# Standing both transposes of a pair together, with their copies one step later, in the second block's two attentions

## The chip, the cores and the metric

One Trainium2 chip, one of its NeuronCores. The metric is the device time of one execution of the whole program in microseconds. The kernel before was run three times: 1111.94 us is the median, 1110.14 us the lowest and 1112.78 us the highest.

## The reference, cut to what matters

Two transformer-like blocks run one after the other over 256 tokens of width 1024, all in float32. The change touches two attentions of the second block, one in its layer "ab" (a dense attention of 256 tokens and 256 context tokens) and one in its layer "cd" (an attention over a neighbourhood and the context, which with 256 tokens is over all 512 keys, with a bias added to the scores).

```python
def dense_attn(q, k, v):                      # layer ab, 8 heads of 64, 2 key heads
    ...
    s = jnp.einsum('bqkgd,bskd->bkgqs', qg, k).astype(jnp.float32) * (dh ** -0.5)
    p = jax.nn.softmax(s, axis=-1).astype(v.dtype)
    o = jnp.einsum('bkgqs,bskd->bqkgd', p, v)
...
def neighborhood_attn(q, k, v, kc, vc, rpb):  # layer cd, 8 heads of 64
    ...
    p = jax.nn.softmax(jnp.concatenate([s_win, s_ctx], axis=-1), axis=-1).astype(v.dtype)
    ...
    o = jnp.einsum('bhrqkw,brkwhd->brqhd', p_win, vb) + jnp.einsum('bhrqc,bchd->brqhd', p_ctx, vc)
```

Each attention is followed by a product with `silu(z)`, an output projection and the residual.

## The kernel before

The program is written engine by engine: each stage is a block in which TensorE (PE), VectorE (DVE), ScalarE (ACT), GpSimd (POOL) and SyncE have a fixed list of instructions each, and semaphores stand between them. No scheduler moves anything; an engine works off its list in the order in which the Python loops write it, and a wait holds up all that stands behind it on that engine. A stage ends when all its engines are through.

Both attentions are cut into **units**: 128 queries of one head against their keys, so that a unit's scores fill one bank of 128 x 512. Layer cd has 16 units (`attend_turned`, from line 1262), layer ab has 24 (`attend_by_feature`, from line 1416; 16 with 512 keys and 8 that hold two halves of 256 keys). A unit goes through these steps:

1. scores on PE (lines 1288 and 1459), written for two units at once, a **pair**, into banks `S + u % 4`;
2. the row maximum on DVE (lines 1355 and 1358, or 1505), and in layer cd the bias with it;
3. the exponential with its row sum on ACT (lines 1397 and 1565) into one of four tiles `probs` (`HELD` is 4);
4. one over the sum on DVE (lines 1363 and 1513), and the product with it, in place: on DVE (lines 1368 and 1519), in layer ab for two units in three on POOL (line 1549);
5. the transpose on PE, `turn(u)`, four 128 x 128 pieces into bank `T + u % 2` (lines 1297 and 1468);
6. the copy of that bank to SBUF on ACT, `copy_turned(u)`, into one of `TURNED` tiles `probsT` (4 in layer cd, 6 in layer ab; lines 1407 and 1574);
7. the product with the values on PE, `values(u)`, again for two units at once (lines 1313 and 1482): units u and u + 1 in layer cd, u and u + 2 in layer ab.

All engines count in steps `i`. In both functions `TURN = 3`: at step `i` PE turns unit `i - 3`, and ACT, after the exponential of unit `i`, copies unit `i - 3`. PE writes the scores of the next pair at odd steps. In layer cd it writes the values of a pair at odd steps as well, `VALUES = 5` steps behind, so the values of units 4 and 5 stand in step 9. In layer ab they stand in even steps, ahead of the transpose, eight or nine steps behind.

Four waits matter here. `turn(u)` waits until unit u is scaled and until the copy of unit u - 2 is done, which frees its bank. `values` waits for the copies of its units. `scores(i)` waits for the exponential of unit i - 3. And the exponential of unit u, whose tile of `probs` was unit u - 4's, waits until that unit has been transposed:

```python
if i >= HELD:
    act.wait_ge(probs_turned, i - HELD + 1)
```

ACT and DVE have work of other kinds between these steps: in layer cd, `finish_scalar` casts the gated outputs (line 2944 at step 3, line 2936 at steps 10, 14 and 18); in layer ab the rest of the convolution branch is worked off one piece a step (`aside`, `aside_scalar`), and the splitting of the next weights (`split_hi`, `split_lo`) closes ACT's and DVE's lists.

Of the kernel before, what the change touches and what calls it, by code (L numbers as in the profile page):

```python
# [130 lines left out]
def build_program(nc, dram, out):  # L131
    plan, first, first_part = slab_plan()
    with ExitStack() as ctx:
# [204 lines left out]
        def keep_busy(bank, n):  # L338


            for _ in range(n):
                nc.tensor.matmul(banks[:, bank, 0:P], ident[:], ident[:], start=True, stop=True)
# [919 lines left out]
        def attend_turned(units, buffers, finish_vector, finish_scalar):  # L1262
# [5 lines left out]
            n_units = len(units)  # L1268
            HELD, TURNED = probs.shape[1], probsT.shape[1]
            S, T = 0, 4  # L1270
            TURN, VALUES, SCALE = 3, 5, 2
            SUMS = 6
            with stage("scores_ready", "max_ready", "probs_ready", "scaled", "probs_turned", "turned_copied",
# [3 lines left out]
                @block.tensor  # L1277
                def _(pe):
                    def scores(i):

                        if i >= 3:
                            pe.wait_ge(probs_ready, i - 2)
                        pair = range(i, min(i + 2, n_units))
                        n_rows = len(units[i]["rows"])
                        for r in range(n_rows):
                            for u in pair:
                                qT, kT, c0, n, _, _, _ = units[u]["rows"][r]
                                mm = nc.tensor.matmul(banks[:, S + u % 4, c0:c0 + n], qT, kT, start=True, stop=True)
                                if r == n_rows - 1:
                                    mm.then_inc(scores_ready, 1)  # L1290

                    def turn(i):
                        pe.wait_ge(scaled, i + 1)
                        if i >= 2:
                            pe.wait_ge(turned_copied, i - 1)
                        for c in range(units[i]["width"] // P):
                            mm = nc.tensor.transpose(banks[:, T + i % 2, c * P:(c + 1) * P],
                                                     probs[:, i % HELD, c * P:(c + 1) * P], ident[:])
                        mm.then_inc(probs_turned, 1)

                    def values(i):
                        pair = range(i, min(i + 2, n_units))
                        pe.wait_ge(turned_copied, pair[-1] + 1)
                        if i >= 8:

                            pe.wait_ge(y_ready, i // 4 - 1)
                        n_rows = len(units[i]["rows"])
                        for r in range(n_rows):
                            n_chunks = len(units[i]["rows"][r][4])
                            for c in range(n_chunks):  # L1310
                                for u in pair:
                                    _, _, c0, _, vs, _, out = units[u]["rows"][r]
                                    mm = nc.tensor.matmul(out, vs[c], probsT[:, u % TURNED, c0 + c * P:c0 + (c + 1) * P],
                                                          start=c == 0, stop=c == n_chunks - 1)
                                    if r == n_rows - 1 and c == n_chunks - 1:
                                        mm.then_inc(values_ready, 1)

                    scores(0)
                    for i in range(n_units + VALUES + 1):
                        if i % 2 == 1 and i + 1 < n_units:  # L1320
                            scores(i + 1)
                            if i == 1:
                                keep_busy(T + 1, 8)
                        if TURN <= i < n_units + TURN:
                            turn(i - TURN)
                        if i % 2 == 1 and 0 <= i - VALUES < n_units:
                            values(i - VALUES)

                @block.vector
                def _(dve):  # L1330
# [54 lines left out]
                @block.scalar  # L1385
                def _(act):
                    def exponential(i):
                        act.wait_ge(max_ready, i + 1)
                        if i >= HELD:

                            act.wait_ge(probs_turned, i - HELD + 1)
                        if i >= SUMS:

                            act.wait_ge(scaled, i - SUMS + 1)
                        src = banks[:, S + i % 4, :]
                        for r, (_, _, c0, n, _, _, _) in enumerate(units[i]["rows"]):
                            last = nc.scalar.activation(probs[:, i % HELD, c0:c0 + n], src[:, c0:c0 + n], ACT.Exp,
                                                        scale=-1.0, bias=nmax[:, i % SUMS, r:r + 1],
                                                        accum_out=total[:, i % SUMS, r:r + 1])
                        last.then_inc(probs_ready, 1)  # L1400

                    def copy_turned(i):
                        act.wait_ge(probs_turned, i + 1)
                        if i >= TURNED:
                            act.wait_ge(values_ready, i - TURNED + 1)
                        w = units[i]["width"]
                        nc.scalar.copy(probsT[:, i % TURNED, 0:w], banks[:, T + i % 2, 0:w]).then_inc(turned_copied, 1)

                    for i in range(n_units + VALUES + 4):
                        if i < n_units:  # L1410
                            exponential(i)
                        if TURN <= i < n_units + TURN:
                            copy_turned(i - TURN)
                        finish_scalar(act, i, y_ready, high_ready)

        def attend_by_feature(units, probs, probsT, finals, gate_chunk, aside, aside_scalar, next_key):
# [5 lines left out]
            n_units = len(units)  # L1422
            HELD, TURNED = len(probs), len(probsT)
            S, T = 0, 4
            SCALE, TURN, VALUES = 2, 3, 8
# [11 lines left out]
            def values_of(u):  # L1437

                return 2 * (u // 4) + u % 2 + 1

            with stage("scores_ready", "max_ready", "probs_ready", "inverted", "scaled_vector", "scaled_pool",
# [8 lines left out]
                def _(pe):  # L1450
# [36 lines left out]
                    for i in range(n_units + VALUES + 2):  # L1487
                        if i % 2 == 1 and i + 1 < n_units:
                            scores(i + 1)
                            if i == 1:  # L1490
                                keep_busy(T + 1, 10)
                        if i >= VALUES and i % 4 == 0 and i - VALUES < n_units:
                            values(i - VALUES)
                        if i >= VALUES and i % 4 == 2 and i - VALUES < n_units:
                            values(i - VALUES - 1)
                        if TURN <= i < n_units + TURN:
                            turn(i - TURN)

                @block.vector
# [53 lines left out]
                @block.scalar  # L1553
                def _(act):
                    def exponential(i):
                        act.wait_ge(max_ready, i + 1)
                        if i >= HELD:

                            act.wait_ge(probs_turned, i - HELD + 1)
                        if i >= SUMS:  # L1560

                            act.wait_ge(inverted, i - SUMS + 1)
                        src = banks[:, S + i % 4, :]
                        for r, (_, _, c0, n, _, _) in enumerate(units[i]["rows"]):
                            last = nc.scalar.activation(probs[i % HELD][:, c0:c0 + n], src[:, c0:c0 + n], ACT.Exp,
                                                        scale=-1.0, bias=nmax[:, i % SUMS, r:r + 1],
                                                        accum_out=total[:, i % SUMS, r:r + 1])
                        last.then_inc(probs_ready, 1)

                    def copy_turned(i):  # L1570
                        act.wait_ge(probs_turned, i + 1)
                        if i >= TURNED:
                            act.wait_ge(values_ready, values_of(i - TURNED))
                        nc.scalar.copy(probsT[i % TURNED], banks[:, T + i % 2, :]).then_inc(turned_copied, 1)

                    more = aside_scalar(aside_vector, aside_done)
                    for i in range(n_units + TURN):
                        if i < n_units:
                            exponential(i)
                        if i >= TURN:  # L1580
                            copy_turned(i - TURN)
                        if i >= ASIDE:
                            advance(more, 1)
                        if i == n_units:
                            advance(more)
                            split_hi(act, next_key, 0)
                    split_hi(act, next_key, 1)
# [1847 lines left out]
```

## Time and profile before

| what | value |
|---|---|
| median of three runs | 1111.94 us (1110.14 to 1112.78) |
| the profiled execution, its own time | 1113.69 us |
| its span, first to last instruction | 1111.9 us |
| PE busy | 1072.9 us (96%), mean granted clock 0.994 of 2.4 GHz |
| DVE busy | 749.9 us (67%) |
| ACT busy | 548.9 us (49%) |
| POOL busy | 62.7 us (6%) |
| attention of layer ab | about 844 to 892 us of the span, 24 units |
| attention of layer cd | about 1050 to 1081 us of the span, 16 units |

The shares are means over stages with different limits, so what the change is worth is read from the two attentions alone. Matmuls are pipelined: a row's time covers the last of them until its result has landed, so the next group can begin before it ends, and the distance between the starts of two groups is what a group takes of PE's time. An idle time stands in brackets at the end of a row, with what ended it.

### The profile page before, as it was taken

How to read it: one execution, taken by the hardware profiler on the slowest of the kernel's cores; microseconds unless marked ns; L12 is line 12 of the kernel's file. 1: busy time of each engine (PE TensorE's matmuls, PEld its weight loads, DVE VectorE, ACT ScalarE, POOL GpSimd, SP SyncE). 2: the span in 40 equal slices, each digit the busy share in tenths (PEclk: the TensorE clock that was granted, in tenths of full speed). 3: DMA queues.
4: the chain of work that ended last, by engine and by line, in shares of the span. 5: the costliest groups of instructions: out<-in, count | busy, mean ns of one | idle time of the engine just before them, and what ended most of it. 6: DMA issues, size and time to landing. Idle time of an engine off the chain costs nothing. (4 is left out here: it accounts for less than half of the span.)

```text
span 1111.9 us, 17675 instructions
## 1 busy us (share of the span) xinstructions
PE 1072.9 (96%) x6914; PEld 921.4 (83%) x6914; DVE 749.9 (67%) x1441; ACT 548.9 (49%) x987; POOL 62.7 (6%) x79
## 2 busy tenths in 40 slices
PE   8999999999999999999999999999998899999986
PEld 7877879899887877789989998798876587989855
DVE  5765756655556566786788888789866945834475
ACT  5543845444444543864444444534546834523273
POOL 1000001000000000000000000100211301000000
PEclk9999999999999999999999999999999999999999
DMA  9768055565555558035855655773247033844100
GB/s 334 253 212 312 2 158 184 176 203 190 189 174 174 189 184 311 31 115 176 190 186 190 197 188 183 246 226 104 88 140 257 2 114 137 221 133 146 22 20 39
DMA packets 55335, 183.35 MB, mean 165 GB/s; under 512 B 21076, under 2 KB 33748, under 8 KB 35796
## 3 DMA queue, kind: packets, MB, share of 16 engines
q1 hardware_dynamic: 55252, 182.22, 49.8%
q8 instruction: 55, 0.90, 0.3%
q14 instruction: 28, 0.23, 0.1%
HBM read 179.31 MB, written 2.90 MB: 164 GB/s over the span
## 5 line engine op out<-in xcount | busy, mean ns | idle before, releaser
L237 DVE TENSOR_TENSOR w_lo<-ring,w_hi 128x1024 fp32r<-128x1024 f32 x260 | 317.2, 1223 | 196.2 <-ACT w_hi L231 193.2
L231 ACT CAST w_hi<-ring 128x1024 fp32r<-128x1024 f32 x260 | 271.8, 1053 | 322.9 <-PE banks L293 322.1
L293 PE MATMUL banks<-f_hi,w_hi 128*128 128x256 f32 x512 | 144.0, 281 | 0.5 <-DVE f_lo L415 0.5
L293 PE MATMUL banks<-f_hi,w_lo 128*128 128x256 f32 x512 | 143.8, 281 | 0.0
L293 PE MATMUL banks<-f_lo,w_hi 128*128 128x256 f32 x512 | 143.8, 281 | 0.0
L293 PE MATMUL banks<-w_hi,u_hi 128*128 128x512 f32 x256 | 100.0, 390 | 0.1
L293 PE MATMUL banks<-w_hi,u_lo 128*128 128x512 f32 x256 | 99.9, 390 | 0.0
L293 PE MATMUL banks<-w_lo,u_hi 128*128 128x512 f32 x256 | 99.9, 390 | 0.0
L293 PEld LDWEIGHTS banks<-f_hi,w_hi 128*128 128x128 f32 x512 | 96.4, 188 | 1.2 <-DVE f_lo L415 0.8
L293 PEld LDWEIGHTS banks<-f_lo,w_hi 128*128 128x128 f32 x512 | 96.5, 188 | 0.5
L293 PEld LDWEIGHTS banks<-f_hi,w_lo 128*128 128x128 f32 x512 | 96.5, 188 | 0.0
L293 PE MATMUL banks<-w_hi,h_hi 128*128 128x512 f32 (+1 forms) x192 | 72.5, 378 | 2.6 <-DVE w_lo L237 2.0
L293 PE MATMUL banks<-w_hi,h_lo 128*128 128x512 f32 (+1 forms) x192 | 72.0, 375 | 0.0
L293 PE MATMUL banks<-w_lo,h_hi 128*128 128x512 f32 (+1 forms) x192 | 72.0, 375 | 0.0
L293 PE MATMUL banks<-shared_hi,w_hi 128*128 128x256 f32 (+1 forms) x192 | 61.8, 322 | 1.5 <-DVE w_lo L237 1.5
L293 PE MATMUL banks<-shared_lo,w_hi 128*128 128x256 f32 (+1 forms) x192 | 61.2, 319 | 0.0
L293 PE MATMUL banks<-shared_hi,w_lo 128*128 128x256 f32 (+1 forms) x192 | 61.1, 318 | 0.0
L293 PEld LDWEIGHTS banks<-w_hi,u_hi 128*128 128x128 f32 x256 | 48.1, 188 | 10.8 <-DVE w_lo L237 0.9
L293 PEld LDWEIGHTS banks<-w_hi,u_lo 128*128 128x128 f32 x256 | 48.0, 188 | 10.2
L293 PEld LDWEIGHTS banks<-w_lo,u_hi 128*128 128x128 f32 x256 | 48.0, 188 | 9.5
L2974 DVE SCALAR_TENSOR_TENSOR ada_rows<-ctx_uT,ctx_w,ada_rows 128x256 f32<-128x256 f32 x120 | 52.6, 479 | 4.2
L293 PE MATMUL banks<-h_hi_cd,w_hi 128*128 128x256 f32 (+1 forms) x160 | 49.8, 311 | 0.4 <-DVE h_lo_cd L436 0.4
(405 smaller groups left out, 2200.1 us busy)
## 6 DMA issues: line engine op xcount, KB each, us to landing
ring<-in_w_up SPq DMA_DIRECT2D x32, 1024.0 KB, 5.1
ring<-in_w_down SPq DMA_DIRECT2D x32, 1024.0 KB, 5.0
ring<-in_w_in SPq DMA_DIRECT2D x23, 1024.0 KB, 5.1
ring<-in_ab_ada SPq DMA_DIRECT2D x12, 1024.0 KB, 5.1
ring<-in_cd_ada SPq DMA_DIRECT2D x12, 1024.0 KB, 5.2
ring<-in_cd_in SPq DMA_DIRECT2D x12, 1024.0 KB, 5.5
ring<-in_w_out SPq DMA_DIRECT2D x8, 1024.0 KB, 7.1
ring<-in_ab_in SPq DMA_DIRECT2D x16, 512.0 KB, 5.2
```

Source lines behind the costliest of these rows:

```text
L231: nc.scalar.copy(w_hi[:, n % PARTS, :], part_source(key, q)).then_inc(hi_ready, 1)
L237: nc.vector.tensor_tensor(w_lo[:, n % PARTS, :], part_source(key, q), w_hi[:, n % PARTS, :].bitcast(F32), ALU.subtract).then_inc(part_read ...
L293: mm = nc.tensor.matmul(dst, a, b, start=first_one and i == 0, stop=last_one and i == 2, skip_group_check=shares_bank)
L2974: ins = dve.scalar_tensor_tensor(out=to(c), in0=tap, scalar=conv_w[:, c, j:j + 1], in1=to(c), op0=ALU.mult, op1=ALU.add)
```

## The change

In both functions PE leaves odd steps without a transpose and writes both transposes of a pair in the following even step, after `values` where that step has any: at step `i` (even) units `i - 4` and `i - 3`. ACT copies unit `i - 4` in place of `i - 3` at step `i`, one step later than before. The constants, the tiles, the banks and all waits stay as they were, and no instruction is added or removed.

```diff
@@ attend_turned, PE
-                        if TURN <= i < n_units + TURN:
-                            turn(i - TURN)
                         if i % 2 == 1 and 0 <= i - VALUES < n_units:
                             values(i - VALUES)
+                        if i % 2 == 0 and TURN < i <= n_units + TURN:
+                            turn(i - TURN - 1)
+                            turn(i - TURN)
@@ attend_turned, ACT
-                        if TURN <= i < n_units + TURN:
-                            copy_turned(i - TURN)
+                        if TURN < i <= n_units + TURN:
+                            copy_turned(i - TURN - 1)
@@ attend_by_feature, PE
-                        if TURN <= i < n_units + TURN:
+                        if i % 2 == 0 and TURN < i <= n_units + TURN:
+                            turn(i - TURN - 1)
                             turn(i - TURN)
@@ attend_by_feature, ACT
-                    for i in range(n_units + TURN):
+                    for i in range(n_units + TURN + 1):
                         if i < n_units:
                             exponential(i)
-                        if i >= TURN:
-                            copy_turned(i - TURN)
+                        if i > TURN:
+                            copy_turned(i - TURN - 1)
```

How this moves the instructions of layer cd on PE, steps 3 to 9: L1288 is the scores of a pair, L1297 a transpose (x4 is one unit, x8 two), L1313 the values of a pair. Before:

```order
L1297 MATMUL banks<-ident,probs_cd_attend 128x128 x8
L1288 MATMUL banks<-kT_cd,qT_cd 128x512 x2
L1297 MATMUL banks<-ident,probs_cd_attend 128x128 x4
L1313 MATMUL banks<-probsT_cd_attend,v_rows_cd 64x128 x8
L1297 MATMUL banks<-ident,probs_cd_attend 128x128 x4
L1288 MATMUL banks<-kT_cd,qT_cd 128x512 x2
L1297 MATMUL banks<-ident,probs_cd_attend 128x128 x4
L1313 MATMUL banks<-probsT_cd_attend,v_rows_cd 64x128 x8
```

The values of a pair stand behind the transpose of the unit that follows the pair. The same stretch of PE with the change:

```order
L1297 MATMUL banks<-ident,probs_cd_attend 128x128 x8
L1288 MATMUL banks<-kT_cd,qT_cd 128x512 x2
L1313 MATMUL banks<-probsT_cd_attend,v_rows_cd 64x128 x8
L1297 MATMUL banks<-ident,probs_cd_attend 128x128 x8
L1288 MATMUL banks<-kT_cd,qT_cd 128x512 x2
L1313 MATMUL banks<-probsT_cd_attend,v_rows_cd 64x128 x8
```

Now only the scores of one pair stand between a pair's second transpose and its values, and both transposes of the next pair stand behind those values. On ACT, layer cd, from the first exponential (L1397, L1398 with the change; L1407 and L1408 are the copies of transposes, L2944 and L2946 the cast of step 3). Before:

```order
L1397 ACTIVATE probs_cd_attend,total<-banks,nmax 128x512 x4
L1407 COPY probsT_cd_attend<-banks 128x512
L2944 CAST y_hi_cd<-mixed 128x1024
L1397 ACTIVATE probs_cd_attend,total<-banks,nmax 128x512
L1407 COPY probsT_cd_attend<-banks 128x512
L1397 ACTIVATE probs_cd_attend,total<-banks,nmax 128x512
L1407 COPY probsT_cd_attend<-banks 128x512
```

With the change:

```order
L1398 ACTIVATE probs_cd_attend,total<-banks,nmax 128x512 x4
L2946 CAST y_hi_cd<-mixed 128x1024
L1398 ACTIVATE probs_cd_attend,total<-banks,nmax 128x512
L1408 COPY probsT_cd_attend<-banks 128x512
L1398 ACTIVATE probs_cd_attend,total<-banks,nmax 128x512
L1408 COPY probsT_cd_attend<-banks 128x512
```

Five exponentials and the cast now stand ahead of the first copy, where four exponentials did, and six ahead of the second where five did. In layer ab on PE, steps 19 to 24 (L1459 and L1460 are scores, L1468 and L1469 transposes, L1482 and L1483 values). Before:

```order
L1468 MATMUL banks<-ident,proj_ab 128x128 x4
L1459 MATMUL banks<-heads_T_ab 128x256 x4
L1468 MATMUL banks<-ident,proj_ab 128x128 x4
L1482 MATMUL banks<-mixed,proj_ab 64x128 x8
L1468 MATMUL banks<-ident,proj_ab 128x128 x4
L1459 MATMUL banks<-heads_T_ab 128x256 x4
L1468 MATMUL banks<-ident,proj_ab 128x128 x4
L1482 MATMUL banks<-mixed,proj_ab 64x128 x8
L1468 MATMUL banks<-ident,proj_ab 128x128 x8
```

With the change:

```order
L1469 MATMUL banks<-ident,proj_ab 128x128 x8
L1460 MATMUL banks<-heads_T_ab 128x256 x4
L1483 MATMUL banks<-mixed,proj_ab 64x128 x8
L1469 MATMUL banks<-ident,proj_ab 128x128 x8
L1460 MATMUL banks<-heads_T_ab 128x256 x4
L1483 MATMUL banks<-mixed,proj_ab 64x128 x8
L1469 MATMUL banks<-ident,proj_ab 128x128 x8
```

The transpose that stood between the scores and the values of other units has moved behind these values. At the end of layer ab, by the same rule, the transpose of unit 22 (step 25 before) comes to stand in step 26, behind the values of units 17 and 19.

## Rows read from the trace of the kernel before

**Rows 1.** The page's table of engines: busy time, share of the span, instructions.

```profile
PE 1072.9 (96%) x6914; PEld 921.4 (83%) x6914; DVE 749.9 (67%) x1441; ACT 548.9 (49%) x987; POOL 62.7 (6%) x79
```

**Rows 2.** Busy us by window: length, PE, PEld, DVE, ACT, POOL, clock, DMA share, GB/s.

```profile
856.00:868.00 12.00, 11.30 (x108) 7.47 (x106) 12.00 (x32) 11.66 (x34) 6.03 (x7) 1.00 0.15 29
868.00:880.00 12.00, 10.75 (x98) 7.09 (x96) 12.00 (x26) 9.54 (x25) 4.53 (x6) 1.00 0.01 3
1050.00:1081.00 31.00, 27.89 (x240) 18.02 (x240) 24.84 (x87) 22.11 (x52) 0.00 (x0) 1.00 0.01 1
```

**Rows 3.** Timeline of PE in layer cd: start, us, instructions, idle before.

```profile
1059.63 1.09 PE L1313 MATMUL banks<-probsT_cd_attend,v_rows_cd 128*64 128x128 f32 x16 [0.86 <-ACT probsT_cd_attend L1407]
...
1062.89 1.09 PE L1313 MATMUL banks<-probsT_cd_attend,v_rows_cd 128*64 128x128 f32 x16
1063.91 0.66 PE L1297 MATMUL banks<-ident,probs_cd_attend 128*128 128x128 f32 x4
1064.50 1.13 PE L1288 MATMUL banks<-kT_cd,qT_cd 64*128 64x512 f32 x4
1065.56 0.66 PE L1297 MATMUL banks<-ident,probs_cd_attend 128*128 128x128 f32 x4
1066.15 1.09 PE L1313 MATMUL banks<-probsT_cd_attend,v_rows_cd 128*64 128x128 f32 x16
1067.17 0.66 PE L1297 MATMUL banks<-ident,probs_cd_attend 128*128 128x128 f32 x4
...
1075.02 1.09 PE L1313 MATMUL banks<-probsT_cd_attend,v_rows_cd 128*64 128x128 f32 x16 [0.24 <-ACT probsT_cd_attend L1407]
...
1079.73 1.09 PE L1313 MATMUL banks<-probsT_cd_attend,v_rows_cd 128*64 128x128 f32 x16 [0.68 <-ACT probsT_cd_attend L1407]
```

**Rows 4.** Timeline of ACT in layer cd.

```profile
1056.22 0.69 ACT L1397 ACTIVATE probs_cd_attend<-banks,nmax 128x512 f32<-128x512 f32 x1 [0.69 <-DVE nmax L1358]
...
1057.37 1.06 ACT L2944 CAST y_hi_cd<-mixed 128x1024 fp32r<-128x1024 f32 x1
1058.31 0.70 ACT L1397 ACTIVATE probs_cd_attend<-banks,nmax 128x512 f32<-128x512 f32 x1
...
1058.98 0.59 ACT L1407 COPY probsT_cd_attend<-banks 128x512 f32<-128x512 f32 x1
1059.45 0.72 ACT L1397 ACTIVATE probs_cd_attend<-banks,nmax 128x512 f32<-128x512 f32 x1
...
1067.87 0.59 ACT L1407 COPY probsT_cd_attend<-banks 128x512 f32<-128x512 f32 x1 [0.34 <-PE banks L1297]
1068.35 0.41 ACT L2936 CAST y_hi_cd<-mixed 128x256 fp32r<-128x256 f32 x1
1068.65 0.69 ACT L1397 ACTIVATE probs_cd_attend<-banks,nmax 128x512 f32<-128x512 f32 x1
...
1076.74 1.09 ACT L1407 COPY probsT_cd_attend<-banks 128x512 f32<-128x512 f32 x2 [0.30 <-PE banks L1297]
```

**Rows 5.** Timeline of PE in layer ab.

```profile
850.26 1.09 PE L1468 MATMUL banks<-ident,proj_ab 128*128 128x128 f32 x8
851.29 1.13 PE L1459 MATMUL banks<-heads_T_ab 64*128 64x512 f32 x4
...
877.62 1.09 PE L1482 MATMUL banks<-mixed,proj_ab 128*64 128x128 f32 x16 [1.25 <-DVE proj_ab L2797]
...
887.24 0.66 PE L1468 MATMUL banks<-ident,proj_ab 128*128 128x128 f32 x4 [2.11 <-DVE proj_ab L1519]
...
889.43 0.32 PE L1482 MATMUL banks<-mixed,proj_ab 128*64 128x128 f32 x1
```

**Rows 6.** Timeline of ACT in layer ab: the exponential of unit 20.

```profile
878.83 0.47 ACT L1565 ACTIVATE proj_ab<-banks,nmax 128x256 f32<-128x256 f32 x1 [1.14 <-DVE nmax L1505]
```

**Rows 7.** Windows ahead of layer ab's attention, columns as in rows 2.

```profile
834.00:835.00 1.00, 0.11 (x2) 0.02 (x1) 1.00 (x2) 0.41 (x1) 0.00 (x0) 0.95 0.97 410
836.00:837.00 1.00, 1.00 (x6) 1.00 (x6) 0.56 (x2) 0.00 (x0) 0.61 (x1) 0.50 1.03 434
```

## The prediction
> **What bounds the kernel now.** I read the table of engines first. PE is busy for 96% of the span [rows 1], so what costs PE time costs the program that time, and what only moves other engines' work costs nothing unless PE waits for it. I then read the busy time by window. In layer cd's attention PE works 27.89 of 31.00 us, DVE 24.84, ACT 22.11 and the clock is at its upper level throughout; in layer ab's attention DVE is busy for 12.00 of 12.00 us in two windows one after the other, PE for 11.30 and 10.75 [rows 2]. So layer ab's middle is set by DVE, and layer cd's by PE. Last I read the timelines to see the rhythm. In layer cd one pair of units takes PE from 1062.89 to 1066.15 us, 3.26 us: values 1.02, transpose 0.59, scores 1.06, transpose 0.59, each the distance between two starts, with no wait between them [rows 3]. ACT keeps up with this: it copies a transposed bank right when it is ready, 0.04 us after the transposes end (1067.17 + 0.66 = 1067.83, copy at 1067.87) [rows 3, 4].
>
> **The change part by part.**
>
> *The joins.* A group of four transposes takes 0.59 us to the next start [rows 3], a group of eight 1.03 us [rows 5], so each join saves PE 0.15 us where PE is the limit. Some pairs stand together already: layer cd has 13 groups of transposes before and 8 after, layer ab 20 and 12. That is 13 joins, at most 13 x 0.15 = 2.0 us. The trace thus agrees with the Trainium skill (Perfetto Trace Analysis, Matmul Optimizations), which asks that matmuls run back to back in batches; by that rule alone the change would give 2.0 us back. In the sum I count the joins at nothing of their own, because of what follows.
>
> *Layer cd, the loop that closes.* I follow one pair, units a and b. The exponential of a's successor in the same tile (a + 4) may not start before a is transposed, by the wait quoted above, and ACT works strictly in turn: exponential of a + 4, copy of a, exponential of b + 4, copy of b. Before, a was transposed right behind the scores of a + 4 and b + 4, and the values of other units then covered ACT's work. Now a and b are transposed only after the values of the pair before, and their own values wait for the copy of b. From the start of one pair's values to the next pair's:
>
> - values 1.02 us to the next start, then four transposes 0.66 until they have landed, and 0.04 until ACT reacts [rows 3, 4];
> - exponential of a + 4: 0.67 (1058.31 to 1058.98); copy of a: 0.47 (1058.98 to 1059.45); exponential of b + 4: 0.67 again [rows 4];
> - copy of b: 0.59 to its end, and 0.06 until the values start (1058.98 + 0.59 = 1059.57, values at 1059.63) [rows 3, 4].
>
> That is 4.18 us, against 3.26 us before. Behind the start of the pair's first transpose ACT needs 0.66 + 0.04 + 0.67 + 0.47 + 0.67 + 0.59 + 0.06 = 3.16 us, while PE has only the eight transposes and the scores, 1.03 + 1.06 = 2.09 us, to do. So PE will wait 1.07 us before the values of each pair. DVE is no part of the loop: the scores of a + 4 and b + 4 are written one period ahead, more than 1.5 us before their exponentials are due, and DVE's 24.84 of 31 us [rows 2] leave it time when the period grows.
>
> The sum for layer cd, in three stretches:
>
> - *The start.* The values of units 0 and 1 stand at 1059.63 us [rows 3]. With the copy of unit 0 behind the exponential of unit 4, ACT goes: exponential of unit 3 at 1056.22, +0.67; the cast, 0.94 to the next start (1057.37 to 1058.31); exponential 0.67; copy 0.47; exponential 0.67; copy 0.59, and 0.06 [rows 4]. That is 1060.29, later by 0.66 us.
> - *Five loops*, from the values of units 0 and 1 to those of units 10 and 11. Before: 1059.63 to 1075.02, 15.39 us [rows 3]. Now 5 x 4.18 = 20.90, and in two of them the cast of a gated output (0.30, 1068.35 to 1068.65) [rows 4] comes to stand between the two copies' exponentials: 21.50. Later by 6.11 us.
> - *The tail*, two more pairs without exponentials. Before: 1075.02 to 1079.73, 4.71 us [rows 3]. Now each is 1.02 + 0.66 + 0.04, then two copies one behind the other, 1.09 [rows 4], and 0.06: 2.87 us, twice, and one more cast of 0.30: 6.04. Later by 1.33 us.
>
> Layer cd: 0.66 + 6.11 + 1.33 = **8.1 us longer**.
>
> *Layer ab.* Here the values follow a pair's transposes two steps later than in layer cd: between the second transpose and the values that need the first copy stand the same scores, but those values need the copy of the first unit alone, 0.66 + 0.04 + 0.67 + 0.59 + 0.06 = 2.02 us behind its transpose's start, against PE's 2.09. So the loop does not close, by a narrow margin. In the first steps a transpose stands behind a copy that now comes one step later, so PE falls back by up to about one ACT step (0.67 + 0.47 = 1.14 us) there; DVE's unbroken queue covers it [rows 2], and costs 1.14 if it does not. The joins save nothing in the middle for the same reason: DVE sets its pace. What is left is the end. The transpose of unit 22 starts at 887.24 after 2.11 us of waiting for its scaling, and the last pair but one's values, 1.02 us, stand behind it; now they stand ahead of it, inside that wait. Against this, unit 16's transpose moves behind the values at 877.62, so that unit 20's exponential, at 878.83, cannot start before 877.62 + 1.02 + 0.66 + 0.04 = 879.34: later by 0.51 [rows 5, 6]. ACT waits 1.14 us for a maximum at that place [rows 6], and waits of this kind, shorter ones, absorb part of the delay in the units that follow; I let 0.2 of the 0.51 reach the scaling of unit 22, so its transpose starts at 887.44. Copy and values follow: 887.44 + 0.66 + 0.04 + 0.59 + 0.06 = 888.79, where these values started at 889.43 [rows 5]. Layer ab: **0.6 us shorter**. The bounds of this term are a gain of 8 x 0.15 + 1.02 = 2.2 us (all joins and the whole move) and a loss of 1.1 us (the first steps' delay uncovered).
>
> No DMA, and no instruction on SP or POOL, is moved; POOL's scaling of layer ab keeps its place and its releaser. The stages behind both attentions shift as they are.
>
> *Sum.* 8.1 - 0.6 = 7.5 us. The durations are from the profiled execution, which took 1113.69 us itself (span 1111.9 us): with the change 1121.2. That execution lies 1.75 us above the median of the three runs, and against the median, 1111.94, the prediction is **1119.4 us**, +0.67%.
>
> **The rivals.**
>
> *The copies keep up; not slower.* ACT is idle for nine of 31 us in layer cd [rows 2]. If the exponentials were done before the transposes land, ACT would copy at once: 0.66 + 0.04 + 1.09 + 0.06 = 1.85 us behind the first transpose's start, less than PE's 2.09. PE would never wait, and the 13 joins would be gained: 1111.94 - 2.0 = 1109.9 us. This decides at 2.09 us, and turns on whether an exponential stands between the two copies. Against it speak the wait on `probs_turned`, which holds each exponential until the transpose of the unit four before has landed, and ACT's fixed order. The page on back-to-back matmuls named above would have it this way.
>
> *The clock falls.* PE's waits of over a microsecond would now come in each period. Ahead of layer ab's attention the granted clock fell from 1.00 to 0.50 after a stretch in which PE was busy for 0.11 of 1.00 us [rows 7], so from 2.4 to 1.2 GHz. In layer cd it stayed at 1.00 over waits of 0.86, 0.24 and 0.68 us [rows 2, 3], and PE would still work 3.11 of 4.18 us. At half the clock the values and the first transpose, 1.02 + 0.66, would take 1.68 us more in each loop: one such loop gives 1121.1, all seven 1119.4 + 11.8 = 1131.2 us. The Trainium skill (TensorE: Matmul & The Clock Gate, A second HAM failure mode: psum-queue depth-cycling) tells of a kernel whose PE idles briefly between groups of matmuls in each iteration, and whose clock swings between its two levels for it; that would be this case.
>
> That the change does not do what it says is excluded by the order of instructions shown above.
>
> **How the numbers follow.** About 0.2% (2.2 us) is what a measurement of this kernel can tell from no change. The forecast has 84%, the clock 9%, the rival that is not slower 5%, and 2% I leave for a smaller delay than worked out. The forecast's own spread: layer ab's bounds (-1.6 to +1.7 about its term), 0.1 us in each of seven loops, and the scatter of the three runs (1110.14 to 1112.78). That gives 1116.9 to 1121.5, and a loop or two at the lower clock reaches 1122.8; I take 1116.9 to 1122.8. The rival that is not slower ends at a gain of 0.18%, so it is mostly no change: slower 0.94, same 0.04, faster 0.02.
>
> **What would show it right or wrong.** In layer cd's attention PE should show a wait of about 1.1 us before most of the values, put down to the copy, where the steady stretch had none; the values should start 4.2 us apart (4.5 in two places, 2.9 to 3.2 at the end); the first exponential of each pair, from unit 6 on, should be released by a transpose and not by a maximum; and the stage should end about 8 us later, counted from its start. In layer ab the values should not wait for copies in the steady stretch, DVE should stay unbroken, the wait for unit 22's scaling should shrink from 2.11 to about 1 us, and the stage should be shorter by half a microsecond or so. The clock should stay at 1.00 in layer cd. It is wrong if layer cd's period stays near 3.26 us, or if exponentials run ahead of the transposes.

## The result, and the profile after

The changed kernel takes 1120.83 us (median of four runs, 1119.19 to 1121.53), the kernel before beside it 1112.04 us (1110.14 to 1112.78). The ratio is 1.0080, with an interval from 1.0062 to 1.0097: slower by 8.8 us (the interval is 6.9 to 10.8), where 7.5 us were forecast.

The profiled executions differ by less: the span is 1117.4 us where it was 1111.9. The pieces: layer ab's first exponential starts 3.07 us earlier (843.65, before 846.72) though nothing ahead of it was changed; layer ab takes 0.66 us less from there to the first matmul of its output projection (843.65 to 888.00, before 846.72 to 891.73); the way from there to layer cd's first scores is 0.40 us shorter (888.00 to 1046.00, before 891.73 to 1050.13); and layer cd, from its first scores to the end of its last values, takes 40.37 us where it took 30.69. That is -3.07 - 0.66 - 0.40 + 9.68 = +5.55. Outside the two attentions no instruction was changed, but the granted clock differs between the two executions: three stretches before had a mean clock of 0.79, 0.89 and 0.83, the same three now have 1.00. How much of the 3.07 and 0.40 us each of them makes is not shown. The windows, columns as in rows 2 (a clock of 1.00 is 2.4 GHz, 0.50 is 1.2), first the kernel before:

```profile
432.00:440.00 8.00, 7.70 (x55) 5.49 (x53) 4.82 (x13) 0.35 (x1) 0.00 (x0) 0.79 1.00 379
828.00:844.00 16.00, 14.27 (x111) 9.92 (x109) 9.29 (x20) 8.11 (x28) 1.04 (x1) 0.89 0.75 280
940.00:950.00 10.00, 9.61 (x71) 9.53 (x70) 8.75 (x17) 6.68 (x12) 2.50 (x2) 0.83 1.01 363
```

The changed kernel:

```profile
432.00:440.00 8.00, 7.70 (x66) 5.73 (x65) 4.89 (x14) 0.94 (x2) 0.00 (x0) 1.00 1.03 391
828.00:844.00 16.00, 13.69 (x113) 8.94 (x103) 9.19 (x21) 7.81 (x26) 1.04 (x1) 1.00 0.92 351
940.00:950.00 10.00, 9.28 (x77) 9.02 (x76) 8.89 (x18) 2.96 (x4) 1.89 (x2) 1.00 0.69 222
```

So a single execution compares well inside a stage, and badly by its end. For layer cd I compare the stage, for the whole the medians.

The timeline of PE in layer cd, changed kernel (the values are L1313, the transposes L1297; rows 3 show the kernel before):

```profile
1046.00 1.99 PE L1288 MATMUL banks<-kT_cd,qT_cd 64*128 64x512 f32 x8 [0.30 <-PEq L759]
...
1056.17 1.09 PE L1313 MATMUL banks<-probsT_cd_attend,v_rows_cd 128*64 128x128 f32 x16 [2.12 <-ACT probsT_cd_attend L1408]
1057.20 1.09 PE L1297 MATMUL banks<-ident,probs_cd_attend 128*128 128x128 f32 x8
1058.22 1.13 PE L1288 MATMUL banks<-kT_cd,qT_cd 64*128 64x512 f32 x4
1060.41 1.09 PE L1313 MATMUL banks<-probsT_cd_attend,v_rows_cd 128*64 128x128 f32 x16 [1.06 <-ACT probsT_cd_attend L1408]
1061.43 1.09 PE L1297 MATMUL banks<-ident,probs_cd_attend 128*128 128x128 f32 x8
...
1064.64 1.09 PE L1313 MATMUL banks<-probsT_cd_attend,v_rows_cd 128*64 128x128 f32 x16 [1.05 <-ACT probsT_cd_attend L1408]
...
1069.17 1.09 PE L1313 MATMUL banks<-probsT_cd_attend,v_rows_cd 128*64 128x128 f32 x16 [1.36 <-ACT probsT_cd_attend L1408]
...
1073.41 1.09 PE L1313 MATMUL banks<-probsT_cd_attend,v_rows_cd 128*64 128x128 f32 x16 [1.06 <-ACT probsT_cd_attend L1408]
...
1077.94 1.62 PE L1313 MATMUL banks<-probsT_cd_attend,v_rows_cd 128*64 128x128 f32 x16 [2.42 <-ACT probsT_cd_attend L1408]
1079.49 1.97 PE L1297 MATMUL banks<-ident,probs_cd_attend 128*128 128x128 f32 x8
1082.13 1.09 PE L1313 MATMUL banks<-probsT_cd_attend,v_rows_cd 128*64 128x128 f32 x16 [0.68 <-ACT probsT_cd_attend L1408]
...
1085.28 1.09 PE L1313 MATMUL banks<-probsT_cd_attend,v_rows_cd 128*64 128x128 f32 x16 [1.03 <-ACT probsT_cd_attend L1408]
```

The rhythm is values, transposes, scores, and then a wait of 1.05 to 1.06 us for ACT's copy, once a period, where the stretch before had none. The values start 4.24 and 4.23 us apart, and 4.53 where a cast stands in between (the wait is 1.36 us there). The values at 1077.94 take 1.55 us to the next start instead of 1.02, and the row of the transposes behind them has 1.97 us instead of 1.09: there the clock fell, as windows of the changed kernel show:

```profile
1077.00:1078.00 1.00, 0.06 (x2) 0.06 (x3) 0.93 (x5) 0.89 (x3) 0.00 (x0) 1.00 0.00 0
1078.00:1079.00 1.00, 1.00 (x14) 1.00 (x16) 0.38 (x1) 0.00 (x0) 0.00 (x0) 0.68 0.07 16
1079.00:1080.00 1.00, 1.00 (x9) 0.67 (x6) 0.37 (x1) 0.00 (x0) 0.00 (x0) 0.50 0.00 0
```

The timeline of ACT in the same stretch, one period, and the maximum on DVE that the first row names:

```profile
1062.17 0.69 ACT L1398 ACTIVATE probs_cd_attend<-banks,nmax 128x512 f32<-128x512 f32 x1 [1.82 <-DVE nmax L1359]
...
1062.85 0.58 ACT L1408 COPY probsT_cd_attend<-banks 128x512 f32<-128x512 f32 x1
1063.32 0.70 ACT L1398 ACTIVATE probs_cd_attend<-banks,nmax 128x512 f32<-128x512 f32 x1
...
1063.99 0.59 ACT L1408 COPY probsT_cd_attend<-banks 128x512 f32<-128x512 f32 x1
```

```profile
1060.25 0.14 DVE L1359 DVE_READ_ACCUMULATOR2_ANT nmax<- 128x1 f32 x1
```

The exponential at 1062.17 has two waits, and the row puts its 1.82 us of idle time down to the maximum. That was done at 1060.25 + 0.14 = 1060.39. What ended last is the first transpose of the pair: it starts at 1061.43, takes 0.66 as in rows 3, and so lands at 1062.09, 0.08 ahead of the exponential. From there the four operations follow one another without a gap, and 1063.99 + 0.59 + 0.06 gives the values at 1064.64.

### The profile page after: what moved, and what is told of

Read it like the earlier page. It is cut to its first block and busy times, and to the rows that moved or that the text cites. A ratio compares the mean times of both kernels' runs of the same rounds, so it can differ in the third digit from the quotient of the medians.

```text
span 1117.4 us, 17675 instructions
## 1 busy us (share of the span) xinstructions
PE 1067.4 (96%) x6914; PEld 917.7 (82%) x6914; DVE 750.5 (67%) x1441; ACT 548.4 (49%) x987; POOL 62.9 (6%) x79
```

## The experiments

All times of layer cd below are from the start of its first scores to the end of its last values: 30.69 us before, 40.37 with the change. The expectations count to the start of the last values, 1.09 us less, and the first four of them from the first exponential, another 2.17 us less.

**Layer ab alone.** The diff is the part of the change in `attend_by_feature`.

> The change in layer ab alone, layer cd as before. Theory (the loss is layer cd's loop of transposes, exponentials, copies and values): layer ab is 0.6 us shorter, so about 1111.4 us against 1112.0, no difference that a measurement can tell; in the profile, from unit 0's exponential to the first matmul of the output projection 44.3 to 44.4 us, where the kernel before has 45.0. Rival (joining the transposes and copying a step later costs in either attention): a good part of the 8.8 us here, 1114 us or more.

Measured: 1111.3 us, the kernel before 1112.52; ratio 0.9993 (0.9972 to 1.0013). From unit 0's exponential (844.93) to the output projection (889.27) 44.34 us, before 45.01; layer cd 30.69, as before. Layer ab bears nothing of the loss.

**Layer cd alone.** The diff is the part in `attend_turned`.

> The change in layer cd alone, layer ab as before. I measure the stage from the start of unit 0's exponential to the start of the last values: 27.43 us before, 37.10 us with the whole change, some 1.0 us of it in one loop at the lower clock. Theory: 36 to 37 us, 1120.5 to 1121.5 us in all, and the values 4.2 us apart. Rival (both layers share the loss): 1117 us or less.

Measured: 1126.51 us (1123.51 to 1132.7), ratio 1.0138 (1.0092 to 1.0184): slower than the theory said. Layer cd takes 41.58 us in the profiled run (1123.51 us), 38.3 on the expectation's count, above the 36 to 37 expected. The values of the steady stretch are 4.23 us apart, as expected; but the clock falls in two loops, not in one. From its windows:

```profile
1058.00:1059.00 1.00, 0.00 (x0) 0.00 (x0) 0.96 (x4) 1.00 (x4) 0.00 (x0) 1.00 0.00 0
1059.00:1060.00 1.00, 0.70 (x8) 0.70 (x10) 1.00 (x2) 0.24 (x1) 0.00 (x0) 0.53 0.00 0
1060.00:1061.00 1.00, 1.00 (x12) 0.87 (x10) 0.96 (x4) 0.00 (x0) 0.00 (x0) 0.50 0.06 16
...
1064.00:1081.00 17.00, 11.65 (x108) 7.74 (x108) 11.78 (x42) 9.72 (x26) 0.00 (x0) 1.00 0.00 0
...
1083.00:1084.00 1.00, 1.00 (x11) 0.67 (x8) 0.04 (x1) 0.00 (x0) 0.00 (x0) 0.50 0.06 16
```

The lower clock, 1.2 GHz (0.50), comes right after the waits of 2.12 and 2.42 us, before the values of units 0 and 10; through 17 us with waits of 0.91 to 1.36 us in between the clock stays at 1.00. The falls cost 1.34 us (a first period of 5.57 us against 4.23) and 1.21 us (4.06 against the 2.85 of the run kept busy, below). The profiled run is the shortest of the four. Over the whole program the four executions of 1123.51, 1123.81, 1129.22 and 1132.7 us had a mean clock of 0.992, 0.991, 0.984 and 0.981, so the two longest go with the lowest clock; where it fell in them is not known, as only the first was traced.

**PE's order alone**, copies at their old step:

```diff
@@ attend_turned, PE as in the change; ACT as before
                         if TURN <= i < n_units + TURN:
                             copy_turned(i - TURN)
```

> Layer cd alone, with PE's new order, but ACT copies at its old step: copy of a, exponential of a + 4, copy of b, so the exponential of b + 4 is no longer ahead of the copy of b. Theory: from the pair's first transpose to its values ACT needs 0.66 + 0.04 + 0.47 + 0.67 + 0.59 + 0.06 = 2.49 us against PE's 2.09, a wait of 0.4 us in place of 1.07, and the tail as long as with the change; the stage 30 to 31 us where the kernel before has 27.43, 1115 us in all. First rival (the late copies alone cost the time): no loss, 1112 us or less. Second rival (PE's order alone costs it, whatever ACT does): 36 us and more, 1120 us.

Measured: 1116.08 us, ratio 1.0032 (1.0011 to 1.0052). Layer cd takes 35.01 us, 31.7 us on the expectation's count (first exponential at 1050.66, last values at 1082.40), a little above the 30 to 31 that were expected. Its PE timeline:

```profile
1057.98 1.64 PE L1313 MATMUL banks<-probsT_cd_attend,v_rows_cd 128*64 128x128 f32 x16 [1.45 <-ACT probsT_cd_attend L1408]
...
1062.65 1.09 PE L1313 MATMUL banks<-probsT_cd_attend,v_rows_cd 128*64 128x128 f32 x16
...
1066.17 1.09 PE L1313 MATMUL banks<-probsT_cd_attend,v_rows_cd 128*64 128x128 f32 x16 [0.34 <-ACT probsT_cd_attend L1408]
...
1069.68 1.09 PE L1313 MATMUL banks<-probsT_cd_attend,v_rows_cd 128*64 128x128 f32 x16 [0.34 <-ACT probsT_cd_attend L1408]
```

The wait is 0.34 us in place of 1.06, as one exponential of 0.67 less between the copies makes it. The excess over the expectation is the first period, 4.67 us against 3.51 for the next ones: the clock was at 0.50 there too. Neither rival holds: the order costs something with the copies on time, but not all.

**Late copies alone**, PE's order as before:

```diff
@@ attend_turned, ACT as in the change; PE as before
                         if TURN <= i < n_units + TURN:
                             turn(i - TURN)
```

> Layer cd alone, with ACT's copies one step later, but PE in its old order. Theory: a transpose still stands ahead of the values before, so exponentials are not held; each pair's second copy comes behind one more exponential, and the stage takes 29 to 30 us where the kernel before has 27.43, 1114 us in all. First rival (the late copies alone cost the time): 36 us, 1120 us. Second rival (PE's order alone costs it): 27.4 us, 1112 us.

Measured: 1115.14 us, ratio 1.0035 (1.0014 to 1.0057); layer cd 32.78 us at a clock of 1.00, 2.09 us more than before, 29.5 on the expectation's count. So the two halves cost 3.2 us (4.32, less 1.16 of clock) and 2.1 us by themselves and 8.3 together (below): the 3 us that are left over arise only when both are there, which fits a second exponential in the path, as it comes there by the two of them; the next run tests this.

**Eight tiles of probabilities**, with the change in layer cd alone:

```diff
-attend_turned(units, (sb3("probs", [P, 4, BANK]), sb3("probsT", [P, 4, BANK])) + sums2,
+attend_turned(units, (sb3("probs", [P, 8, BANK]), sb3("probsT", [P, 4, BANK])) + sums2,
```

> Layer cd alone with the whole change, and eight tiles of probabilities in place of four, so no exponential waits for the transpose of the unit four before. I measure the stage from its first scores to the start of its last values: 29.60 us before, 39.25 with the whole change, 40.49 with layer cd alone. Theory: the exponential of a + 4 runs ahead of the transposes and leaves the path; copy of a, exponential of b + 4, copy of b stay, 2.49 us against PE's 2.09, so it costs as much as the order alone with copies at their old step: 33 to 34.5 us, 1115 to 1117 us in all. Rival (the wait for the tile is not what holds; ACT's order does it all): 38 us and more, 1120 us. Other rival (the wait holds it all): 29.5 us, 1112 us.

Measured: 1118.17 us, ratio 1.0050 (1.0034 to 1.0066); layer cd 36.76 us, 35.67 on the expectation's count, above the 33 to 34.5 expected. Two rows of its PE timeline and two windows show why:

```profile
1058.76 1.97 PE L1313 MATMUL banks<-probsT_cd_attend,v_rows_cd 128*64 128x128 f32 x16 [2.12 <-ACT probsT_cd_attend L1408]
...
1067.12 1.09 PE L1313 MATMUL banks<-probsT_cd_attend,v_rows_cd 128*64 128x128 f32 x16 [0.33 <-ACT probsT_cd_attend L1408]
```

```profile
1059.00:1060.00 1.00, 1.00 (x12) 1.00 (x12) 1.00 (x3) 0.39 (x2) 0.00 (x0) 0.50 0.07 16
...
1063.00:1085.00 22.00, 17.03 (x172) 11.90 (x172) 13.98 (x49) 13.69 (x33) 0.00 (x0) 1.00 0.00 1
```

The steady wait is 0.33 us, as with the order alone, so the hold on the tiles is worth one exponential in the path, as the theory has it: the period is 3.51 us in place of 4.23, and an exponential takes 0.67. The first wait of 2.12 us is still there, and the clock fell behind it: the first period took 4.85 us against 3.51 for the next, 1.34 us more, and without it the stage would lie inside what was expected.

**Copies in pairs**, four tiles, PE's new order, layer cd alone:

```diff
+if i % 2 == 0 and TURN < i <= n_units + TURN:
+    copy_turned(i - TURN - 1)
+    copy_turned(i - TURN)
 if i < n_units:
     exponential(i)
-if TURN <= i < n_units + TURN:
-    copy_turned(i - TURN)
```

> Layer cd alone with PE's new order and four tiles, but ACT copies both units of a pair one behind the other ahead of the exponential of that step, so no exponential stands between a transpose and its copy. Theory: 0.66 + 0.04 + 1.09 + 0.06 = 1.85 us from the first transpose to the values, less than PE's 2.09, no wait in the steady stretch: the values 3.1 to 3.2 us apart there, the stage 29.5 to 30 us, 1112 to 1113 us in all. Rival (the transposes behind the values of the pair before cost the time, whatever stands between the copies): 33 us and more, 1116 us.

Measured: 1112.28 us, ratio 0.9998 (0.9977 to 1.0019); layer cd 30.89 us. Its PE timeline in the steady stretch:

```profile
1060.04 1.09 PE L1313 MATMUL banks<-probsT_cd_attend,v_rows_cd 128*64 128x128 f32 x16
1061.06 1.11 PE L1297 MATMUL banks<-ident,probs_cd_attend 128*128 128x128 f32 x8
1062.10 1.13 PE L1288 MATMUL banks<-kT_cd,qT_cd 64*128 64x512 f32 x4
1063.16 1.09 PE L1313 MATMUL banks<-probsT_cd_attend,v_rows_cd 128*64 128x128 f32 x16
```

PE has the same order as in the changed kernel, and no wait in this stretch: 3.12 us a period, less than the 3.26 of the kernel before. Only the exponentials between transpose and copy are gone. The rival, by which the transposes' place alone costs the time, is out. What is gained up to there is lost at the end: the last three pairs wait 0.73 us each for their copies.

**Values two steps later**, six tiles of transposed probabilities, with the change in layer cd alone:

```diff
-TURN, VALUES, SCALE = 3, 5, 2
+TURN, VALUES, SCALE = 3, 7, 2
-attend_turned(units, (sb3("probs", [P, 4, BANK]), sb3("probsT", [P, 4, BANK])) + sums2,
+attend_turned(units, (sb3("probs", [P, 4, BANK]), sb3("probsT", [P, 6, BANK])) + sums2,
```

> Layer cd alone with the whole change, PE's order and late copies, but the values two steps later (VALUES 7) and six tiles of transposed probabilities for it, as layer ab has it. Theory: the values no longer wait for the copies of the pair just transposed, the loop is open, and what remains is that the exponentials wait for their tiles: 29 to 30 us for the stage, 1111.5 to 1113 us in all. Rival (exponentials held by transposes are a loop of their own, through scaling and transposing): 34 us and more, 1117 us.

Measured: 1113.68 us, ratio 1.0014 (0.9996 to 1.0032); layer cd 30.79 us. The exponentials and copies are in the change's order, and some exponentials are still held by their tiles (those at 1064.20 and 1067.46 us start 0.08 and 0.09 after the first transpose of a pair lands); but the values no longer wait for the copies just made, and the loop is open.

**The change, kept busy in its two long waits:**

```diff
+if i in (VALUES, VALUES + 10):
+    if i > VALUES:
+        pe.wait_ge(y_ready, 2)
+    keep_busy(7, 8)
 if i % 2 == 1 and 0 <= i - VALUES < n_units:
     values(i - VALUES)
```

> The whole change, with eight dummy matmuls (about 1.9 us) on PE in each of the two longest waits of layer cd, before the values of units 0 and 10, where PE waits 2.1 and 2.4 us for a copy. They fill waits and move nothing else. Theory (the lower clock that showed in the change's trace right after such a wait is a second cost, of 1.0 us for each fall, beside the loop's 8.1): the clock stays at 1.00 in layer cd, the stage takes 38.0 to 38.4 us where the change took 39.25, and the whole 1119.5 to 1120 us; what the loop costs stays. Rival (the clock's fall comes from the rhythm of short waits, not from the long ones): the clock falls in other places, and the stage stays at 39 us or more. Other rival (the clock is most of the loss): 1115 us or less.

Measured: 1119.17 us, ratio 1.0062 (1.0041 to 1.0082), the kernel before 1112.28; layer cd 39.01 us, against 40.37 with the change. From its PE timeline (L342 are the dummies; like the values they count double in the trace):

```profile
1076.84 1.95 PE L342 MATMUL banks<-ident 128*128 128x128 f32 x16
1079.41 1.09 PE L1313 MATMUL banks<-probsT_cd_attend,v_rows_cd 128*64 128x128 f32 x16 [0.63 <-ACT probsT_cd_attend L1412]
...
1082.26 1.09 PE L1313 MATMUL banks<-probsT_cd_attend,v_rows_cd 128*64 128x128 f32 x16 [0.73 <-ACT probsT_cd_attend L1412]
```

The clock is 1.00 all through layer cd, and the period after the values of unit 10 is 2.85 us where the change's was 4.19. All other periods are the same to 0.01 or 0.02 us. So in the change's profiled run the loop costs 39.01 - 30.69 = 8.32 us, and the clock some 1.3 (1.34 in that period). This is one execution of each: the medians differ by 1.7 us, and their intervals overlap.

**Two versions that join the transposes and keep the copies at their old step**, both with the change in layer ab. The first has the values two steps later, as above:

> A version meant to beat both: layer ab with the change; layer cd with PE's new order, the copies at their old step, and the values two steps later with six tiles of transposed probabilities. Theory: nothing waits in the steady stretch, so the joins show at last: the stage of layer cd 28.2 to 28.5 us from its first scores to its last values, where the kernel before has 29.60, layer ab 0.6 us shorter, 1110 to 1110.5 us in all where the kernel before has 1112, a difference near the edge of what a measurement can tell. Rival (DVE is the limit as soon as PE is relieved): 29.6 us and no difference in layer cd.

Measured: 1109.5 us, the kernel before 1113.4; ratio 0.9967 (0.9948 to 0.9986). Layer cd takes 29.10 us, 28.0 on the expectation's count. From its PE timeline:

```profile
1063.73 1.09 PE L1313 MATMUL banks<-probsT_cd_attend,v_rows_cd 128*64 128x128 f32 x16
...
1066.84 1.09 PE L1313 MATMUL banks<-probsT_cd_attend,v_rows_cd 128*64 128x128 f32 x16
```

The second writes the joined transposes ahead of the values:

```diff
-if TURN <= i < n_units + TURN:
+if i % 2 == 1 and TURN <= i < n_units + TURN:
     turn(i - TURN)
+    turn(i - TURN + 1)
 if i % 2 == 1 and 0 <= i - VALUES < n_units:
     values(i - VALUES)
```

> Layer ab with the change; in layer cd both transposes of a pair stand right behind the scores and ahead of the values of the pair before (odd steps, the second one a step earlier than in the kernel before), with the copies at their old step and no tile added. Theory: the transposes are joined, but the values of the pair before stand behind them, so a pair's transposes have 1.02 us more ahead of their own values and no exponential waits: the stage 28.4 to 28.8 us where the kernel before has 29.60, and with layer ab 1110 to 1111 us. Rival (any joining costs layer cd its exponentials' lead): 31 us and more, 1114 us.

Measured: 1110.48 us, ratio 0.9972 (0.9953 to 0.9991); layer cd 29.57 us, 28.5 on the expectation's count, and layer ab 44.33 us. Both beat the kernel before, by 0.28 to 0.33%; the two cannot be told apart. In the stages themselves 2.3 and 1.8 us are gained (1.59 and 1.12 in layer cd, 0.67 in layer ab); the medians say 3.9 and 2.9, and the intervals hold both. The period is 3.11 us in both where the kernel before has 3.26: that is the 0.15 us of one join, as the prediction sized it. The rest of the gain in layer cd lies in the start and the end of the stage, and is not the joins' alone. So the joins do give time back, and the joining is not what made the change slow.

## Why the prediction was right, and where it missed

*Layer cd's loop* was forecast at 8.1 us, and with the clock held it is 8.32. By its stretches, in the changed kernel: the first values come 10.17 us after the first scores, 0.67 later than before (forecast 0.66). The five loops take 1077.94 - 1056.17 = 21.77 us (forecast 21.50), the period 4.23 or 4.24 (forecast 4.18): of this 0.04 is that the exponentials start 0.08 after the transpose lands, where the sum took the 0.04 of a copy. The tail takes 1085.28 - 1077.94 = 7.34 us (forecast 6.04), and in the run kept busy 2.85 for the first of the two periods (forecast 2.87). The mechanism is shown by the runs that take one piece out each: with either of the two exponentials out of the path the wait is a third (0.34 and 0.33 us), with both out it is none, and with later values the loop is open.

*Layer ab* was forecast 0.6 us shorter, and is 0.66 shorter in the changed kernel, 0.67 to 0.68 in the four others that have this part. DVE stayed unbroken, 12.00 of 12.00 us in the same two windows as in rows 2. One detail of the end came differently. The timeline of PE there, changed kernel:

```profile
881.00 0.32 PE L1483 MATMUL banks<-probsT_ab_attend,proj_ab 128*64 128x128 f32 x1 [0.99 <-ACT mixed L1576]
...
882.02 1.09 PE L1469 MATMUL banks<-ident,proj_ab 128*128 128x128 f32 x8
...
884.37 1.38 PE L1469 MATMUL banks<-ident,proj_ab 128*128 128x128 f32 x8 [0.23 <-DVE proj_ab L1521]
```

The wait for unit 22's scaling shrank from 2.11 us [rows 5] to 0.23, not to about 1; the other 0.99 now stand earlier, before the values of units 16 and 18, for a copy that comes one step later. The end is set by DVE's scaling either way: it ends 40.67 us after the first exponential, before 40.46, and this 0.21 is the 0.2 that the sum had let through. So the sum came out.

*The step that failed* is the clock. The forecast had it at 1.00 in layer cd, and put a fall to 0.50 down as a rival with 9%. It fell in the changed kernel's profiled run, for one loop, and in two loops of layer cd alone. The rival's price was 1.68 us for a loop; the falls traced in layer cd cost 1.16 to 1.34. The rival was wrong in its reason: it took the short waits of each period for the danger, and the falls came only behind longer ones, of 1.45 to 2.42 us, before the values of unit 0 or 10. These longer waits follow from the forecast's own times for the start and the last loop, but it did not name them. The Trainium skill's case of a clock that swings with short idle times in every iteration (TensorE: Matmul & The Clock Gate, A second HAM failure mode: psum-queue depth-cycling) is thus not this one: through 17 us of one-microsecond waits the clock held. The forecast of 7.5 us is short of the 8.8 measured by about one such fall. That the fall is what is missing is not shown: one of the four executions was traced, and the interval of 6.9 to 10.8 us holds 7.5 as well.

*What the profile would show* was right but for one label: of the five held exponentials four stand in the trace as released by DVE's maximum, and one (1057.94 us) as waiting for nothing that the trace shows, none by the transpose; only the times of both show which came last.

*The rival that is not slower* failed at the point it named, an exponential between the two copies. With these taken out (copies in pairs) its steady stretch is what was measured, no wait and 3.12 us a period, but not its gain of 2.0 us: the copies of the last pairs, with nothing to cover them, take it back (layer cd 30.89 us against 30.69).

## What to carry to other kernels

Before two steps of a pipeline are moved together, count what each in-order engine must do between the first result and the one that consumes the last, and compare it with the work left to the waiting engine; here 3.16 against 2.09 us told the wait per period before any run (1.07 us, measured 1.05 to 1.06). A buffer that is released late is a wait on another engine's queue, and whatever stands behind it in that queue, here the copies, becomes late with it. And where the join is worth having, give the consumer one more period, or write the joined transposes ahead of the values of the pair before: both gained here (layer cd 29.10 and 29.57 us). Writing the copies ahead of the held exponentials took the wait away, but gained nothing in all.

## What was not expected of the hardware

The clock's fall is no fixed feature of a kernel. The kernel before had it in three places outside layer cd in one execution (0.79, 0.89 and 0.83 in the windows given above), and the changed kernel had 1.00 in the same three, where nothing was changed. In layer cd four traces have waits of 1.40 us or more before values (the change, layer cd alone, PE's order alone, eight tiles), eight waits in all, and five of them were followed by a fall. A wait of 2.12 us before the first values was, in layer cd alone and with eight tiles, but not in the changed kernel; both waits of 2.42 us were; with PE's order alone one of 1.45 us was and one of 1.40 was not, and one of 1.70 us with eight tiles was not. So a wait of that length is a risk of 1.2 to 1.3 us here, not a certain cost. With eight dummy matmuls in each of the change's two long waits no fall showed in the one execution traced. As one of these waits went without a fall in the changed kernel too, it is not shown that the dummies prevent it.
